# Order of work in a two-block network: a head's outputs behind a later gate pair, and weight roundings of attention moved

## What was changed

In the recurrent stage the outputs of head h-1 are issued after the third pair of head h's first gate product, no longer after the second. In both attention layers the rounding of the second `out` unit (hi on ScalarE, lo on VectorE) leaves its place behind the taking of the values, and is done at the start of step 17 of 19 (AH + 1). On VectorE the lo part of the last rounding in the stage of queries and keys goes behind the scaling of the last pair of heads.

```diff
@@ ScalarE, attention
                 def step(h, r, n_, g):
                     mid, back = 1 <= n_ <= AH, 2 <= n_ < AH + 2
                     memory = n_ - 1 >= QH
+                    if n_ == AH + 1:
+                        split_hi(UNITS[f"out{l}"] + 1, 1)
                     if back:
                         copy(h - 2, n_ - 2 >= QH, 0)
...
                             values_taken(half, count, width)
-                        split_hi(n + m + 2, i % 2, WIDTHS[n + m + 2])
+                        if not final or i < count - 1:
+                            split_hi(n + m + 2, i % 2, WIDTHS[n + m + 2])
                 head_steps(act, step, 2)
@@ VectorE, attention
                 for m in range(2 * pairs):
                     if m:
                         rest_heads(m - 1)
-                    split_lo(n + m + 2, m % 2, WIDTHS[n + m + 2])
+                    if m < 2 * pairs - 1:
+                        split_lo(n + m + 2, m % 2, WIDTHS[n + m + 2])
                     if m == 0:
                         dve.wait_ge(*norm_a[l].at("copied", 1))
                     scaled(m)
+                    if m == 2 * pairs - 1:
+                        split_lo(n + m + 2, m % 2, WIDTHS[n + m + 2])
...
                     rb = (r + 1) % 3
+                    if n_ == AH + 1:
+                        split_lo(UNITS[f"out{l}"] + 1, 1)
                     summed = biased if banded else largest
...
-                        split_lo(n + m + 2, i % 2, WIDTHS[n + m + 2])
+                        if not final or i < count - 1:
+                            split_lo(n + m + 2, i % 2, WIDTHS[n + m + 2])
                 head_steps(dve, step, 2)
@@ TensorE, recurrent heads
                 gate(h, 0, 2)
+                gate(h, 0, 4)
                 if h:
                     outputs(h - 1)
-                gate(h, 0, 4)
                 pe.wait_ge(mx["k"], h + 1)
                 pe.wait_ge(mx["score_read"], 9 * h + 1)
                 pe.wait_ge(mx["o_read"], 2 * (h // 2) + 1)
```

## What the kernel has to compute

```python
def hgrn2_mixer(q, f_logit, i, og, lb, head_g):            # first block, per head
    def step(S, inp):                                      # per chunk
        q_, k_, v_, a_ = inp
        o_inter = jnp.einsum('bhtk,bhkv->bhtv', q_ * jnp.exp(a_), S)
        diff = a_[:, :, :, None, :] - a_[:, :, None, :, :]
        decay = jnp.exp(jnp.where(causal, diff, -jnp.inf))
        scores = jnp.einsum('bhtsk,bhsk->bhts', q_[:, :, :, None, :] * decay, k_)
        o = o_inter + jnp.einsum('bhts,bhsv->bhtv', scores, v_)
        a_last = a_[:, :, -1:, :]
        S = jnp.exp(a_last[:, :, 0, :])[..., None] * S + jnp.einsum(
            'bhsk,bhsv->bhkv', k_ * jnp.exp(a_last - a_), v_)
        return S, o
...
        mix = jax.nn.sigmoid(ga) * (o_a @ w_branch_a[l]) + jax.nn.sigmoid(gb) * (o_b @ w_branch_b[l])
        h = h + mix @ w_out[l]
...
    for i in range(DEPTH_2):                               # second block
        h = rmsnorm_2(x, norm_mix[i])
        ...
        y_tok = windowed_gqa(...)        # layer 0; layer 1: neighbourhood_attn(...)
        y_mem = memory_attn(...)
        x = x + jnp.concatenate([y_tok, y_mem], axis=-1) @ w_out[i]
        h = rmsnorm_2(x, norm_ffn[i])
        gu = h @ w_gate_up[i]
        x = x + (jax.nn.silu(gu[..., :D_FF_2]) * gu[..., D_FF_2:]) @ w_down[i]
```

## The kernel as it stood

| | before |
|---|---|
| time, median of 3 runs | 2042.89 us (2042.88 to 2044.48) |
| profiled execution | 2042.71 us, span 2040.9 us |
| TensorE busy | 2008.5 us, 98% |
| VectorE, ScalarE, GpSimd busy | 53%, 43%, 9% |
| granted TensorE clock | 0.999 |
| DMA | 175 MB, mean 86 GB/s |

### Profiler output for the unedited kernel

The page is one execution under the profiler, slowest core; times in us unless marked ns, Lnnn a source line. Parts: engine busy times, 40 slices in busy tenths (PEclk is TensorE's granted clock), DMA queues, the critical chain, the costliest instruction groups (busy, mean ns, idle before and its releaser), DMA issues.

```text
span 2040.9 us, 31877 instructions
## 1 busy us (share of the span) xinstructions
PE 2008.5 (98%) x11679; PEld 1760.2 (86%) x11679; DVE 1091.1 (53%) x1896; ACT 879.3 (43%) x1400; POOL 191.9 (9%) x183
## 2 busy tenths in 40 slices
PE   8999999999999999999999999999999999999998
PEld 8989888999988988888988888888889988888887
DVE  4224788656662656577754433444666654434443
ACT  5534555543321554457833322334656643312233
POOL 0004000210110010001001100110014001100100
PEclk9999999999999999999999999999999999999999
DMA  4322111233333233332023332332322133332332
GB/s 137 103 82 77 52 43 42 63 93 88 91 104 114 82 92 108 109 104 62 2 80 95 92 107 83 99 108 78 104 85 64 32 96 99 103 92 84 99 98 80
DMA packets 321922, 175.00 MB, mean 86 GB/s; under 512 B 6560, under 2 KB 319136, under 8 KB 321840
## 3 DMA queue, kind: packets, MB, share of 16 engines
q1 hardware_dynamic: 321840, 173.92, 29.3%
HBM read 171.80 MB, written 2.10 MB: 85 GB/s over the span
## 4 chain that ended last, share of the span: by engine, by line
PE 69%; DVE 0%; issue 0%; ACT 0%; POOL 0%; POOLq 0%; DVEq 0%; ACTq 0%
PE ps L2058 39%; PE ps L2064 20%; PE ps L2652 3%; PE ps L2612 2%; PE ps L2637 2%; PE ps L2589 1%; PE ps L2590 1%; PE ps L2531 0%; PE ps L2689 0%; PE ps L2176 0%; ACT w_hi L782 0%; PE ps L2436 0%; PE ps L2166 0%; PE ps L2537 0%; DVE w_lo L1285 0%
## 5 line engine op out<-in xcount | busy, mean ns | idle before, releaser
L2058 PE MATMUL ps<-z_hi,w_hi 128*128 128x512 f32 (+2 forms) x2128 | 644.3, 343 | 1.1 <-DVE qf L1398 0.6
L2058 PE MATMUL ps<-z_lo,w_hi 128*128 128x512 f32 (+2 forms) x2128 | 635.0, 339 | 0.0
L1285 DVE TENSOR_TENSOR w_lo<-raw,w_hi 128x1024 fp32r<-128x1024 f32 (+2 forms) x298 | 385.7, 1294 | 431.2 <-ACT w_hi L782 429.8
L782 ACT ACTIVATE w_hi<-raw 128x1024 fp32r<-128x1024 f32 (+2 forms) x298 | 328.3, 1102 | 437.8 <-PE ps L2064 404.1
L2064 PE MATMUL ps<-z_hi,w_lo 128*128 128x512 f32 (+2 forms) x2128 | 446.2, 339 | 0.0
L2058 PEld LDWEIGHTS ps<-z_hi,w_hi 128*128 128x128 f32 x2128 | 366.9, 189 | 52.8 <-issue 5.7
L2058 PEld LDWEIGHTS ps<-z_lo,w_hi 128*128 128x128 f32 x2128 | 365.4, 188 | 44.8
L2064 PEld LDWEIGHTS ps<-z_hi,w_lo 128*128 128x128 f32 x2128 | 345.5, 188 | 45.0
L2058 PE MATMUL ps<-g_hi,w_hi 128*128 128x512 f32 (+1 forms) x539 | 209.6, 390 | 0.5 <-POOL g_lo L715 0.5
L2058 PE MATMUL ps<-g_lo,w_hi 128*128 128x512 f32 (+1 forms) x539 | 208.9, 389 | 0.0
L715 POOL TENSOR_TENSOR g_lo<-gv,g_hi 128x512 f32 x66 | 85.8, 1300 | 1063.7 <-ACT g_hi L1154 1063.7
(11 more groups left out here) (332 smaller groups left out, 2369.6 us busy)
## 6 DMA issues: line engine op xcount, KB each, us to landing
raw<-w_gate_up SPq DMA_DIRECT2D x88, 512.0 KB, 3.7
raw<-w_down SPq DMA_DIRECT2D x48, 704.0 KB, 4.4
raw<-w_in SPq DMA_DIRECT2D x44, 512.0 KB, 3.7
raw<-w_up SPq DMA_DIRECT2D x44, 512.0 KB, 3.7
raw<-w_out SPq DMA_DIRECT2D x24, 512.0 KB, 3.7
raw<-w_in_b SPq DMA_DIRECT2D x14, 512.0 KB, 3.6
raw<-w_in_a SPq DMA_DIRECT2D x12, 512.0 KB, 3.5
raw<-w_branch SPq DMA_DIRECT2D x8, 512.0 KB, 3.6
```

The costliest lines, as they stand in the source:

```text
L782: act.activation(w_hi[s][:, 0:width], raw[s][:, 0:width], ACT.Copy).then_inc(hi_done, 1)
L1285: dve.tensor_tensor(w_lo[s][:, 0:width], raw[s][:, 0:width], w_hi[s][:, 0:width].bitcast(F32), ALU.subtract).then_inc(lo_done, 1)
L2058: pe.matmul(out, w_hi[s][:, w0 + k * P:w0 + (k + 1) * P], rhs[:, lo:lo + width], start=a, stop=False)
```

## Timing with the edit

Run time stayed within half a per cent, down by 0.37%.

The kernel after takes 2035.73 us (median of 7 runs, 2035.28 to 2037.10); before took 2043.22 us (7 runs, 2042.88 to 2044.98) on the same chip. The ratio is 0.9963, 95% interval 0.9952 to 0.9975: 7.5 us less. Some runs of both kernels are about 1.5 us longer than the rest, with a mean granted clock of 0.998 in place of 0.999, and the profiled run of after (2037.10 us, span 2035.3 us) is one of them while that of before is not, so 1.5 us must be taken from it when spans are compared.

What follows compares the result with a forecast made beforehand. The prediction took TensorE, busy for 98% of the span, as the bound, with only idle gaps to win. Recurrent heads -6.2, attention -1.9 + 1.8 - 0.5 sum to -6.8 us: 2036.1 us, range 2033.3 to 2039.6.

Steps and rivals of the forecast that it cites:

- the outputs no longer wait for a masked copy: Recurrent heads: TensorE's 7 idle times before the outputs, 8.8 us, are VectorE's masked copy; a gate pair put there removes all.
- What comes back in every second head: Heads 2, 4 and 6: scores right after the outputs wait for ScalarE's read, some 0.85 us each, 2.6 us in all.
- the net of the recurrent heads: Recurrent heads: 8.8 us of waits before the outputs go, 2.6 us come back before the scores; net -6.2 us.
- Attention: Both attention layers: three terms, -1.9 us at the first turned blocks, +1.8 in the last heads, -0.5 in layer 0.
- The first turned blocks: Attention: TensorE's waits in two places for these blocks, 1.9 us, both go once the weight rounding is moved; -1.9 us.
- The last head: Attention: the moved rounding stands before the last head's copies with no scores left to hide it; +0.9 us a layer, +1.8.
- The scaling ahead of the rounding in layer 0: Layer 0 attention: scaling before VectorE's weight rounding brings the last query pair some 0.5 us forward, out of a 1.2 us wait; -0.5.
- The rival: Late roundings hold the last head's chain in both layers, GpSimd's product makes VectorE late in every head; 6 us eaten, 2044 us.

## Afterwards

### Why the prediction was right, and in two terms wrong

**The total.** The time was forecast as 2036.1 us, in a range from 2033.3 to 2039.6, and faster by more than 0.2% with a chance of 0.89. It measured 2035.73 us, 7.5 us less than before (2043.22).

**The main cause: the outputs no longer wait for a masked copy.** Before, TensorE stood idle for 1.24 to 1.27 us at the start of the outputs of seven heads, 8.8 us in all, until VectorE had put level 6, the last level, into the scores that these outputs are made from. One more gate pair now runs in that time, and the wait is gone. With this move alone the kernel took 2036.74 us against 2043.48 us for before, and its shortest runs 2035.4 us, close to those of the whole change (2035.3); from the scores of head 0 to those of head 7 it needs 157.06 us, the whole change 157.08 and before 164.58. The profile named this idle time "issue", as if nothing was waited for. The forecast read it as the copy, which ended 0.1 us before the idle time did in all seven heads, and that was right.

**What comes back in every second head.** The forecast put 0.85 us on each of heads 2, 4 and 6, 2.6 us in all, since the scores come straight after the outputs there and ScalarE must first read the outputs' bank. Measured were three waits of 0.91 us, 2.7 us in all. With a gate tile put in between, these waits vanished and the kernel was some 0.5 us shorter.

**Mis-sized: the net of the recurrent heads, -6.2 us forecast, -7.5 measured.** The sum counted waits alone, as the forecast held that only idle gaps can be won; the waits as measured give 8.8 - 2.7 = 6.1 us. The remaining 1.4 us, 0.2 us a head, were not in any wait, and between the scores of head 0 and those of head 7 the busy time of TensorE fell from 155.00 to 153.54 us. The change also takes one passage between the gate product and small products out of every head. Before, the first two gate matmuls after the outputs took 0.35 us from start to start and the next two 0.24. A tile put between outputs and scores, that is one passage more, made the odd heads 0.19 us longer (22.22 against 22.03 us), though nothing was waited for. The Trainium skill's page "TensorE: Matmul & The Clock Gate", section "Step-by-step: what each phase is for", says that the drain of a matmul is hidden under the fill of the next while they stream; this trace agrees in so far as two matmuls of one product take 0.22 (outputs) or 0.24 us (gate), and two at the border between them 0.31 to 0.35 us. That it is the drain which shows at the border is not shown by a run.

**Attention, -0.6 us forecast, -0.1 measured.** The forecast had three terms here (-1.9 + 1.8 - 0.5), and a fourth was missing.
- The first turned blocks: both waits (0.86 and 1.07 us) went, as forecast.
- The last head: forecast +0.9 us a layer, since ScalarE's rounding of 1.05 us stands ahead of the copy of the last head; measured was a wait of 0.76 us in each layer. VectorE's part of the rounding (1.23 us) held nothing on the path: the wait for its last head outputs is 0.6 us a layer in both kernels.
- The scaling ahead of the rounding in layer 0: forecast -0.5, measured -0.9 us. The scaling not only began earlier, it also took 1.38 us in place of 1.84, as less of it ran beside GpSimd's bias products (0.3 us in place of 0.8 us).
- **The step that failed:** the same reorder was priced in layer 0 alone. In layer 1 it makes the weights' lo part late: the values' second unit is wanted at 1507.98 and ready at 1508.93, a wait of 1.0 us that before did not have. With the old order in layer 1 alone the kernel took 2034.47 us, 1.1 to 1.3 us less than the whole change, and the wait was gone. In layer 1 TensorE starts on the first unit at 1503.60, so it has only 4.4 us of matmuls before it wants the second; in layer 0, where a unit holds four tiles in place of two and scores run in between, it has 6.8 us. GpSimd adds to it: its bias sums stretch the late lo part from 0.96 to 1.76 us.

With attention changed alone the kernel took 2043.55 us against 2043.48 for before, and 0.1 to 0.3 us less than before where runs of equal granted clock are compared. So it was in part luck that the forecast's total came so near: the missing 1.3 us of the heads and the missed wait of 1.0 us in layer 1 had opposite signs.

**The rival.** By it the late roundings hold the whole chain of the last head, and GpSimd's product beside VectorE's work on the scores makes VectorE late, so that the gain is eaten and the time is 2044 us. Of the first part only 0.76 us a layer came. The second did not come: the outputs start without a wait in all seven heads, 0.20 to 0.24 us after the end of the masked copy. That is little: before, 0.1 us passed from the copy's end to the matmul that waited for it, so a copy some 0.1 us later would be waited for again (an estimate from these rows).

### What to carry to other kernels

An idle time named "issue" in front of an instruction with a semaphore wait can be a real wait: look for the operation of another engine that ended just before it does (0.1 us here). Where one product waits and independent tiles are at hand, put in as many as the gap is long, then look at who reads the result next. Count how often the order of work changes from one product to another, too, as each such passage cost 0.2 us here outside of any wait. A reorder made in a loop over layers has to be priced in each of them, as the slack (here 4.4 against 6.8 us of matmuls ahead) differs; and work moved out of a busy spot to the end of a stage costs there almost what it gave (1.5 us of 1.9 here), when nothing is left at that end to hide it.

### What the runs showed of the hardware

- VectorE operations on two SBUF tensors can stretch beside GpSimd's: the rounding of 128x768 took 0.95 us with GpSimd idle and 1.76 beside its bias sums, the scaling of 64x1024 took 1.21 and 1.76. The one that starts first keeps its time and the other is late. In layer 1 after, the scaling began at 1506.03 and took 1.22 us, while a sum of GpSimd of 128x384 that began at 1506.12 took 2.00 us in place of 1.01; the rounding that VectorE began at 1507.17, inside that sum, was the one that stretched. The Trainium skill's page "SBUF — State Buffer", section "SBUF: two separate sides", says that such a VectorE operation and one of GpSimd exclude each other for a whole instruction. The trace agrees.
- One more passage from gate matmuls (128x264) to small ones and back cost TensorE about 0.2 us in this kernel, in which no wait is booked and it counts as busy (22.22 against 22.03 us from scores to scores).
- In the profile of after the granted clock fell to 0.50, 1.2 GHz, for about 3.4 us from 867.1 us on, with TensorE busy before it; the profiles with the outputs moved alone and with a gate tile put between outputs and scores show the same at about the same place (from 867.1 and 865.7 us), and the three other profiles do not. Runs of before with a mean clock of 0.998 are as much longer (2044.57 against 2043.07 us). What sets it off remains open.
